# Two late layers of a 4-layer fp32 model: memory prepared beside the first projection, its key and value tiles spread over three places

### What is the reference?

```python
def second_block(x, mem, positions, ...):
    h = x
    for l in range(2):
        h = h + hybrid_mixer(rmsnorm(h, attn_norm[l]), positions, l, w_in[l], ...)
        h = h + memory_cross_attention(rmsnorm(h, cross_norm[l]), rmsnorm(mem, mem_norm[l]),
                                       cross_wq[l], cross_wkv[l], cross_wo[l])
        h = h + squared_relu_mlp(rmsnorm(h, mlp_norm[l]), mlp_w1[l], mlp_w2[l])
    return rmsnorm(h, final_norm)

# hybrid_mixer: n @ w_in gives a low-rank q (256) and kv (128), a rotary key (32) and the q, k, v of
# 6 differential and 4 further heads; q and kv are normed and projected up (w_uq, w_ukv) to 6 heads
# of 96, of which 32 columns are rotated; 22 score maps of 256 x 256 go through a causal softmax and
# their values; the result goes through w_out.
# memory_cross_attention:
#   kv = rmsnorm(mem) @ wkv          # 256 x 1024 @ 1024 x 2048: keys, then values
#   s  = (n @ wq, 4 heads of 256) against the keys; softmax; times the values; @ wo
# squared_relu_mlp: square(relu(n @ w1)) @ w2, inner width 4096
```

### Which lines change?

The memory is normed by ScalarE and VectorE after the first group of w_in, and turned and split after the fourth, into tiles of its own (mh, ml). They lie where raw had its slots 4 to 7, so that the ring of the late weights has four slots for eight. The low-rank columns are normed in the same place and turned and split after the third group, into cqh and cql. The 16 tiles of cross_wkv are issued in three places: four while the heads are rotated and turned, eight in the maps (steps 0 to 13, half a tile or a whole one in a step), and four around the turn of the norm after w_out. The cross scores of the first two heads come ahead of the loop, those of head h + 2 ahead of the values of head h. The barriers of the three engines in these stages are replaced by waits on the single results. Of the idle_work products, those before the low-rank turn, the head turn and the cross norm's turn go, and those before cross_wo are 10 for 12. For layer 1 the memory is loaded again as soon as o2, whose place it takes, has been turned in layer 0.

```diff
@@ -66,7 +66,8 @@
 TW = 512
 KG = KT // TK
 RAW = 12
-LATE_RAW = 8
+LATE_RAW = 4
+KV_RAW = 8
 CNV = 6
 EXPERT_TILES = 12
 MOE_RING = RAW + 2 * CNV
@@ -143,8 +144,10 @@
             after += [cut(a["w_in_2"][l], kg, c0, width) for kg in range(KG)]
         after += [cut(a["mla_w_uq_2"][l], 0, c0, 288, 2) for c0 in (0, 288)]
         after += [cut(a["mla_w_ukv_2"][l], 0, c0, 384, 1) for c0 in (0, 384)]
-        after += whole(a["cross_wkv_2"][l], KG, 2 * D)
+        memory = whole(a["cross_wkv_2"][l], KG, 2 * D)
+        after += memory[:3 * KG]
         after += whole(a["w_out_2"][l], KG, D)
+        after += memory[3 * KG:]
         after += whole(a["cross_wq_2"][l], KG, D)
         after += whole(a["cross_wo_2"][l], KG, D)
         for f in range(2):
...
 
+        halves = ExitStack()
+        sb("raw_low", [P, LATE_RAW, TK * TW], F32, halves)
+        mh = sb("mh", [P, KT, T], F32R, halves)
+        ml = sb("ml", [P, KT, T], F32R, halves)
...
@@ -363,10 +377,15 @@
             r = slice(HD * (h % 2), HD * (h % 2) + HD)
             items.append((mqT[r, h // 2, :], mkT[r, h // 2, :], alibi[:, DIFF_H + h, :], HD ** -0.5, mv[:, :, h * HD:(h + 1) * HD], 6, h * HD))
         N_MAPS = len(items)
+        CROSS_BANKS, CROSS_TURNED = (2, 3), (0, 1)
         GROUP_ENDS = (MLA_H, MLA_H + DIFF_H, MLA_H + 2 * DIFF_H, N_MAPS)
         CHUNKS = (0, 4, 6, 10, 12, 16, 18, N_MAPS)
         N_CHUNKS = len(CHUNKS) - 1
-        KV_FROM = 3
+        KV_PIECES = {**{step: 2 for step in (0, 1, 2)}, **{step: 1 for step in (3, 4, 6, 7, 8, 9, 10, 11, 12, 13)}}
+        KV_TILE_ENDS = [step for step in range(N_MAPS) if step in KV_PIECES
+                        and sum(KV_PIECES.get(s, 0) for s in range(step + 1)) % 2 == 0]
+        KV_GROUP_ENDS = (4, 13)
+        HEAD_BANKS = (4, 5, 1)
         MSUM, MSQ_IN, MSQ_OUT, MREC = 200, 202, 208, 214
         LAM_INIT = [0.8 - 0.6 * math.exp(-0.3 * l) for l in range(DEPTH)]
         TWO_PI_PARTS = (6.28125, 0.0019350051879882812, 3.019915981956753e-07)
...
@@ -620,8 +640,11 @@
             pool.dma_start(posi[:, :], a["positions_2"][0].partition_broadcast(P)).then_inc(pos_loaded, 16)
             pool.dma_start(posqi[:, :], a["positions_2"][0].rearrange("(h p) -> p h", p=P), allow_slow_non_contiguous=True).then_inc(pos_loaded, 16)
             for layer in range(DEPTH):
-                for s in STAGES:
-                    pool.wait_ge(s, MEM_FROM[layer])
+                if layer == 0:
+                    for s in STAGES:
+                        pool.wait_ge(s, MEM_FROM)
+                else:
+                    pool.wait_ge(w_used, moe_start[1] + n_moe + len(PROJ) * KG + 3 * KG + 4 + 1)
                 pool.dma_start(memx[:, :, :], a["mem_2"][0].rearrange("(h p) d -> p h d", p=P)).then_inc(mem_loaded, 16)
             pool.wait_ge(w_used, FINAL_FROM + 1)
...
@@ -694,6 +717,35 @@
                             mm(o, wh[:, k, ch], al[:, kt, :], False, False)
                             last = mm(o, wl[:, k, ch], ah[:, kt, :], False, stop)
                     last.then_inc(w_used, 1)
+
+            def pairs_read(back):
+
+                for parity in range(2):
+                    reads = (me.g - back - parity + 1) // 2
+                    if reads > 0:
+                        pe.wait_ge(gemm_free[parity], reads)
+
+            def memory_pieces(nb, pieces, b):
+
+                for i in pieces:
+                    kg, k = i // TK, i % TK
+                    if k == 0:
+                        me.memory_tile = tile()
+                    wh, wl = me.memory_tile
+                    kt = kg * TK + k
+                    if nb < 2:
+                        for eb in range(TW // P):
+                            ch = slice(eb * P, eb * P + P)
+                            o = PS[:, b + eb // 2, (eb % 2) * T:(eb % 2 + 1) * T]
+                            mm(o, wh[:, k, ch], mh[:, kt, :], kt == 0 and eb % 2 == 0, False)
+                            mm(o, wh[:, k, ch], ml[:, kt, :], False, False)
+                            last = mm(o, wl[:, k, ch], mh[:, kt, :], False, kt == KT - 1)
+                    else:
+                        for half in range(NH2):
+                            tok = slice(half * P, half * P + P)
+                            last = three(PS[:, b + half, :], mh[:, kt, tok], ml[:, kt, tok], wh[:, k, :], wl[:, k, :], kt == 0, kt == KT - 1)
+                    if k == TK - 1:
+                        last.then_inc(w_used, 1)
 
             def wide(actsh, actsl, kts, first=True, final=True, quarters=False):
 
@@ -974,26 +1026,31 @@
                 turn(xn, b0=4, pieces=2, idle=(14, 0))
                 me.fresh = KG
 
-                for c0, width, channel_major in PROJ:
+                for j, (c0, width, channel_major) in enumerate(PROJ):
                     cols_pair(width) if channel_major else rows_pair(KT, width)
-                me.barrier()
-
-                turn(cq, 3, idle=(17, 3))
-                me.wait(turn_ready)
+                    if j == 2:
+                        me.wait(cq_rows)
+                        turn(cq, 3, wait=False, b0=4, signal=cq_turned)
+                    if j == 3:
+                        me.wait(cq_split)
+                        me.wait(mem_rows)
+                        turn(memx, wait=False, b0=4, signal=mem_turned)
+
                 for kts, width, k0 in ((2, 288, 0), (2, 288, 0), (1, 384, 2), (1, 384, 2)):
-                    rows_pair(kts, width, k0=k0)
-                for rows in (qrow, krow):
-                    if rows is qrow:
-                        idle_work(20, 7)
+                    rows_pair(kts, width, k0=k0, ah=cqh, al=cql)
+                me.wait(mem_split)
+                b = open_pair()
+                for rows, pieces in ((qrow, range(0, 6)), (krow, range(6, 8))):
+                    memory_pieces(0, pieces, b)
                     me.wait(rows_ready)
-                    for b in range(3):
-                        for h in (2 * b, 2 * b + 1):
+                    for i, bank in enumerate(HEAD_BANKS):
+                        for h in (2 * i, 2 * i + 1):
                             for half in range(NH2):
-                                last = pe.transpose(PS[0:MLA_QK, 4 + b, (h % 2) * T + half * P:(h % 2) * T + half * P + P],
+                                last = pe.transpose(PS[0:MLA_QK, bank, (h % 2) * T + half * P:(h % 2) * T + half * P + P],
                                                     rows[:, half, h * MLA_QK:(h + 1) * MLA_QK], ident[:, :])
                     last.then_inc(turned, 1)
-                    me.wait(heads_copied)
-                me.barrier()
+                    if rows is qrow:
+                        me.wait(heads_copied)
 
 
                 def scores(i):
@@ -1010,40 +1067,13 @@
                     mm(PS[:, b, T + c0:T + c0 + HD], pT[:, i % 2, P:2 * P], v[:, 0, :], True, False)
                     mm(PS[:, b, T + c0:T + c0 + HD], pT[:, i % 2, 2 * P:BLK], v[:, 1, :], False, True).then_inc(pv_done, 1)
 
-                def kv_tile(t):
-
-                    nb, kg = t // KG, t % KG
-                    if kg == 0 and nb > 0:
-                        me.wait(kv_free, 2)
-                    wh, wl = tile()
-                    if nb < 2:
-                        for k in range(TK):
-                            kt = kg * TK + k
-                            for eb in range(TW // P):
-                                ch = slice(eb * P, eb * P + P)
-                                o = PS[:, 6 + eb // 2, (eb % 2) * T:(eb % 2 + 1) * T]
-                                mm(o, wh[:, k, ch], ah[:, kt, :], kt == 0 and eb % 2 == 0, False)
-                                mm(o, wh[:, k, ch], al[:, kt, :], False, False)
-                                last = mm(o, wl[:, k, ch], ah[:, kt, :], False, kt == KT - 1)
-                    else:
-                        for half in range(NH2):
-                            tok = slice(half * P, half * P + P)
-                            for k in range(TK):
-                                kt = kg * TK + k
-                                last = three(PS[:, 6 + half, :], ah[:, kt, tok], al[:, kt, tok], wh[:, k, :], wl[:, k, :], kt == 0, kt == KT - 1)
-                    last.then_inc(w_used, 1)
-
-                for b in range(4):
-                    for kt in (2 * b, 2 * b + 1):
-                        for half in range(NH2):
-                            c = (kt % 2) * T + half * P
-                            last = pe.transpose(PS[:, 4 + b, c:c + P], memx[:, half, kt * P:(kt + 1) * P], ident[:, :])
-                    last.then_inc(mem_turned, 1)
+                me.wait(heads_copied)
+                done = 0
                 for step in range(N_MAPS + 3):
+                    if step == 2:
+                        pairs_read(0)
                     if step < N_MAPS:
                         scores(step)
-                    if step == KV_FROM:
-                        me.wait(mem_split)
                     if step >= 3:
```

(201 more changed lines are left out.)

22 lines of the change are left out of this document (14 added, 8 removed).

### What did one profiled run look like?

How to read it: one execution, slowest core, us unless ns; L and a number is a source line. 1 busy time by engine, 2 the same in 40 slices (tenths; PEclk the granted TensorE clock), 3 DMA queues, 4 the chain that set the end, 5 groups by cost and what they waited for, 6 DMA issues and landing times.

```text
span 2318.4 us, 32467 instructions
## 1 busy us (share of the span) xinstructions
PE 2065.1 (89%) x12787; PEld 1531.3 (66%) x12787; DVE 892.1 (38%) x1859; ACT 715.4 (31%) x1183; POOL 81.3 (4%) x100
## 2 busy tenths in 40 slices
PE   8899888888899898889898498998999979989998
PEld 8875444343498764444444297887989878778896
DVE  5951111111175531111111455663545555645443
ACT  5321110110144311011010244543545444435553
POOL 3800000000000000000000000000000000000000
PEclk9999999999899999998989799989999999899999
DMA  8059999999961469999999452333465542233651
GB/s 289 29 218 389 422 422 422 422 422 422 414 223 49 168 257 421 422 422 422 422 422 422 172 185 75 111 104 103 155 195 180 141 131 92 91 109 121 198 175 71
DMA packets 147044, 575.46 MB, mean 248 GB/s; under 512 B 12626, under 2 KB 24860, under 8 KB 97788
## 3 DMA queue, kind: packets, MB, share of 16 engines
q1 hardware_dynamic: 144732, 566.75, 64.0%
q0 software_dynamic: 2208, 7.28, 1.0%
HBM read 572.93 MB, written 1.05 MB: 248 GB/s over the span
## 4 chain that ended last, share of the span: by engine, by line
PE 61%; DMA 20%; DVE 8%; SPq 6%; issue 2%; ACT 2%; ACTq 1%; DVEq 0%; POOL 0%; PEldq 0%
PE PS L637 58%; DMA raw_more<-in_expert_w_up_dram 10%; DMA raw<-in_expert_w_up_dram 9%; SPq L505 4%; DVE gb L1589 2%; DVE w_lo L1470 1%; PE PS L723 1%; SPq L468 1%; ACTq L404 1%; PE PS L1056 1%; ACT w_hi L1124 0%; SPq L450 0%; DMA raw<-in_even_w_in_dram 0%; PE PS L843 0%; ACT PS L1130 0%
## 5 line engine op out<-in xcount | busy, mean ns | idle before, releaser
L1470 DVE TENSOR_TENSOR w_lo<-raw,w_hi 128x1024 fp32r<-128x1024 f32 (+3 forms) x324 | 378.4, 1178 | 339.6 <-ACT w_hi L1124 337.3
L1124 ACT ACTIVATE w_hi<-raw 128x1024 fp32r<-128x1024 f32 (+3 forms) x324 | 325.3, 1016 | 315.1 <-PE PS L637 285.5
L637 PE MATMUL PS<-ah,w_hi 128*128 128x256 f32 x1216 | 348.3, 286 | 5.8 <-issue 3.3
L637 PE MATMUL PS<-al,w_hi 128*128 128x256 f32 x1216 | 345.7, 284 | 0.0
L637 PE MATMUL PS<-ah,w_lo 128*128 128x256 f32 x1216 | 345.5, 284 | 0.0
L637 PEld LDWEIGHTS PS<-ah,w_hi 128*128 128x128 f32 x1216 | 235.2, 193 | 7.7 <-issue 4.3
L637 PEld LDWEIGHTS PS<-al,w_hi 128*128 128x128 f32 x1216 | 235.2, 193 | 0.1
L637 PEld LDWEIGHTS PS<-ah,w_lo 128*128 128x128 f32 x1216 | 235.0, 193 | 0.0
L637 PE MATMUL PS<-raw,xe 128*32 128x512 f32 x1024 | 140.5, 658 | 51.7 <-DMA raw<-in_expert_w_up_dram 49.9
L637 PE MATMUL PS<-raw_more,xe 128*32 128x512 f32 x1024 | 134.3, 634 | 43.5 <-DMA raw_more<-in_expert_w_up_dram 43.4
L1733 DVE COPY back<-PS 128x256 f32<-128x256 f32 x64 | 27.0, 421 | 359.8 <-PE PS L844 359.8
(11 more groups left out here) (324 smaller groups left out, 2487.7 us busy)
## 6 DMA issues: line engine op xcount, KB each, us to landing
raw<-in_expert_w_up_dram SPq DMA_DIRECT2D x128, 1024.0 KB, 26.2
raw_more<-in_expert_w_up_dram SPq DMA_DIRECT2D x128, 1024.0 KB, 26.2
raw<-in_expert_w_down_dram SPq DMA_DIRECT2D x64, 1024.0 KB, 22.3
raw_more<-in_expert_w_down_dram SPq DMA_DIRECT2D x64, 1024.0 KB, 23.2
raw<-in_mlp_w_dram SPq DMA_DIRECT2D x128, 512.0 KB, 4.2
raw<-in_cross_wkv_dram SPq DMA_DIRECT2D x32, 512.0 KB, 3.9
raw<-in_odd_w_qkv_dram SPq DMA_DIRECT2D x24, 512.0 KB, 8.1
raw<-in_even_w_in_dram SPq DMA_DIRECT2D x20, 512.0 KB, 10.7
```

The lines of the kernel that those rows point to most:

```text
L637: return pe.matmul(outp, lhsT, rhs, start=start, stop=stop, skip_group_check=True)
L1124: act.activation(tile_view(w_hi, d % CNV, d), tile_view(raw, slots[n], d), ACT.Copy).then_inc(hi_ready, 1)
L1470: dve.tensor_tensor(tile_view(w_lo, d % CNV, d), tile_view(raw, slots[n], d), tile_view(w_hi, d % CNV, d), ALU.subtract).then_inc(lo_ready, 1)
```

### What were the times without the change?

| | before |
|---|---|
| time, median of 3 | 2321.88 us (2321.21 to 2322.2) |
| time of the profiled execution | 2320.14 us |
| its span | 2318.4 us |
| TensorE busy | 2065.1 us (89%) |
| VectorE busy | 892.1 us (38%) |
| ScalarE busy | 715.4 us (31%) |
| the chain that ended last | TensorE 61%, DMA 20%, VectorE 8%, the queue of the loads 6% |
| mean granted TensorE clock | 0.945 of full speed |

### What did the forecast say?

TensorE was taken to set the pace in the late layers. Per layer 8 + 1 + 24 - 6 + 7 + 1 = 35 us, 70 us for both, gave 2252 us; with new waits 2258 us, range 2238 to 2285.

### Faster or slower?

Faster: a run takes 1.6% less time than it did.

The kernel after took 2286.04 us (median of 4, 2281.98 to 2288.35) against 2322.04 us before: a ratio of 0.9843, 95% interval 0.9826 to 0.9860, so 36 us less. That lies 1 us above the range forecast, and the forecast saving was 64 us. The profiled execution took 2286.83 us.

A forecast was written before the change was run, and what follows sets the result against it.

The forecast's parts named there:

- cross attention: Cross attention of each late layer: loses waits for probabilities, barriers and part of its slow clock, about 7 us.
- the length of a map step once its memory tile is gone: Maps of each late layer: 2.76 us for a step without a memory tile, against 4.5 us with one.
- The first term: Between w_in and the first small projection: TensorE spends about 8.6 us, only 0.8 us work; about 8 us go.
- The other two: To the first score, 17.2 us hole filled by four memory tiles, 1 us less; maps, 98.7 to some 75 us, 24 less.
- the stretch around the output norm: Behind w_out: four tiles, 10.3 us, a hole hides about 4, so 6 us added; 1 us goes with the barrier.
- The steps without a memory tile: Map steps after step 13 in each late layer: 2.76 us each.
- The steps with half a tile, and the first ones: Map steps up to step 13 in each late layer: about 3.2 us each.
- a map step with a whole memory tile: Maps before the change: such a step takes 4.5 us.
- The rival named in the prediction: Late weight loads, four-slot ring: half a microsecond on each of 264 tiles adds 132 us, about 2385 us; chance slower 0.04.

### Why the prediction had the direction right and the size wrong

The forecast was 64 us less, from 2322 to 2258 us (2238 to 2285); the kernel came to 2286 us, 36 us less.

**What made it faster.** The gain comes from the memory being normed, turned and split beside the first projection, the barriers taken away and the cross scores moved up, and not from spreading the memory tiles. With these parts kept and all 16 memory tiles put back into the maps the kernel took 2279.0 us against 2319.4 us before (ratio 0.9836, interval 0.9813 to 0.9859), as much as the full change saved (0.9843, 0.9826 to 0.9860). In that run's trace 11.7 and 8.5 us per layer went before the first map was turned, 7 us in cross attention and about 2 us around the norm between them. How the first amount divides between the barriers and the earlier norm, and the second between the barriers and the earlier scores, was not run apart.

**The step that failed: the length of a map step once its memory tile is gone.** Each layer was to lose 33 us from the first product of w_in to the turn of the maps' output: 8 us ahead of the head rotation, 1 us from there to the first score, and 24 us in the maps. It lost 17.3 us (184.7 to 167.5) and 9.9 us (183.4 to 173.4). The first term held roughly (7.6 and 6.1 us). The other two, 25 us together, came to 9.6 and 3.8 us. Nearly all of that miss lies in the maps: from the first score to the turn of the output they took 88.4 and 94.3 us, where 75 us were forecast. Outside this path the terms held: cross attention lost 7.0 us as forecast (30.1 to 23.2), and the stretch around the output norm grew by 3.4 us where 5 us net were forecast. Two terms of the maps were too small:

- *The steps without a memory tile.* The forecast took 2.76 us for each of the last eleven steps, from the last rows of the trace before. Those steps compute no scores any more, and they ran at a granted clock of 0.50. After, a late step with scores takes 3.69 us, five or six of them in a layer, and nothing but TensorE stands in it: the trace shows 1.65 us of scores, 1.54 of values, 0.85 of turns, overlapping a little, at a granted clock of 0.50. The last eleven steps took 36.8 and 37.0 us to the turn of the output, against 30 us forecast.
- *The steps with half a tile, and the first ones.* The forecast took 3.2 us for each of the first fourteen steps, 45 us; they took 51.6 and 57.2 us. The prediction named the slow clock as a cost only in cross attention. In the maps it was 1.00 before over 70 us, as long as each step carried a whole memory tile of about 2.9 us. After, it was 0.94 over the steps with half a tile and 0.50 over those without, and in layer 1 the half clock also took steps that had half a tile: two took 6.24 us, where 3.38 us is the length at the full clock. The eleven steps behind the first turned map took 42.0 us in layer 0 and 47.6 us in layer 1, against 35 us forecast. With twelve constant products added to each step from step 15 on (2304.3 us), these eleven earlier steps, unchanged, took 40.4 us in layer 1 at a clock of 1.00. So some 7 us of the 47.6 are the clock, and 5 us over the forecast are there at the full clock too: whole tiles in the first steps, waits, and 3.38 us for a step with half a tile in place of 3.2.

Two smaller readings were off as well. The stretch from the head rotation to the first score was read as 17.2 us, up to 1422.3 us of the trace before. The product there is that of map 2; map 0 was scored from 1418.5 us on, and map 2 waited while VectorE split the memory. The row of the first two maps in the kernel before:

```profile
1418.50 1.48 PE L637 MATMUL PS<-ka,qa 96*128 96x128 f32 x8
```

So that stretch was 13.4 us long, and it grew to 17.9 us in place of shrinking by 1 us. The 3.8 us are missing from the 98.7 us read for the maps, though, so this error cancels in the sum. And from the third one on a map step with a whole memory tile took 4.76 to 4.86 us before, not 4.5.

That the clock is the cause and not a companion of the late steps' length is shown by adding constant products to the steps from 15 on. With six more per step the granted clock was 1.00, the step's own work took 1.9 us and the kernel 2281.8 us; with three (2289.3 us), one and the same step took 4.97 us at the half clock and 2.66 us at the full one. The other engines thus allow a step as short as 2.66 us, which is less than the 2.76 us forecast. But the added products cost about what the clock gave back: neither kernel can be told from the full change in its time. The Trainium skill, "TensorE: Matmul & The Clock Gate", Part 1, says that "the default state is throttled, and activity releases the throttle"; the trace agrees as far as the added products took the late steps from a granted clock of 0.50 to 1.00. It was not idleness alone, though: in the late steps after, TensorE was busy 20.4 of 21 us, in small products of 64 to 256 columns, and the clock stayed at 0.50.

**How it begins.** The step behind each group of memory tiles stalls. On VectorE the split of the next weight tile (1.2 us, it waits for ScalarE's rounding) and the copy of the group's keys or values (0.7 us) stand ahead of the next map's maximum. VectorE's timeline behind the first group in layer 0 of the kernel after:

```profile
1435.47 1.23 DVE L1524 TENSOR_TENSOR w_lo<-raw,w_hi 128x1024 fp32r<-128x1024 f32 x1 [2.01 <-ACT w_hi L1170]
1436.61 0.69 DVE L2089 COPY raw<-PS 128x512 f32<-128x512 f32 x1
1437.21 0.28 DVE L2097 CUSTOM_DVE_ANT_0 sc<-PS,causal 128x128 f32<-128x128 f32 x1
```

 TensorE waited 1.8 and 1.9 us for the probabilities there in layer 0 and 1.8 and 2.2 us in layer 1, and the fall of the clock follows these stalls in both layers. With the half tiles moved to steps 3 to 10 and 12 to 19 (2275.0 us) the half-clock steps moved too, to the steps behind the gap (5.78, 6.24 and 4.38 us). That the stall starts the fall is read from these traces and was not taken apart by a run. The stall alone does not settle it: in the kernel with twelve added products from step 15 on the first of these stalls, 1.8 us long in layer 1 too, was followed by steps at 1.00. What decides whether the clock falls stays open.

**Why the spreading brought nothing.** Of the 16 memory tiles of a layer six now lie ahead of the first turned map, six behind it in the maps and four behind w_out. From the first turned map on it saved 16.0 and 9.5 us there against the run with all 16 in them. But those products cost time at their new places: 10.5 and 8.9 us more before the first turned map, since the score pipeline starts only behind them, and 5.6 and 4.9 us around the output norm. The sum is +0.1 us in layer 0 and +4.3 us in layer 1.

**The rival named in the prediction,** loads that come late from a ring of four slots, is out: with only that change the kernel before took 2319.7 us against 2319.4 us, and the stretch from cross_wo through the wide layer to the next layer took 217.0 us before and after. Nor did norming the memory inside the first projection cost anything that the trace shows: from the first product of w_in to the end of its groups TensorE took 54.4 us after, of which 2.2 us are the two turns put in there, and 52.2 us before.

### What carries over to other kernels?

Work that fills an engine's holes also carries its clock: before you take dense products out of a latency-bound pipeline, price the steps that stay behind at the half clock too, from a step that does the same things (here 3.69 us and not 2.76). Look at which item of a pipeline a row shows before calling it the start, and at what clock the row ran before taking its length as a price. Moving preparation off the path (here the memory's norm and split, and barriers) was worth all of the 36 us; undo the more intricate half of such a change alone before keeping it.

### What did the hardware show?

TensorE stood at the half clock with no gap in its work: 13.00 of 13 us busy at 0.50 in the run with three added constant products per step, and 20.42 of 21 us in the kernel after. The same 235 instructions of the maps took 40.4 us at a granted clock of 1.00 and 47.6 us at a mean of 0.82, in two kernels that do not differ there. A 128-column fp32 constant product is recorded as two instructions and takes 0.24 us at the full clock (twelve took 2.84 us from first start to last end, in 24 instructions); three of them took 0.83 us at the full clock and 1.49 us at the half one.
